# Hybrid decoder layer on 8 cores: where the last five of the sample's state updates are placed

## The diff under test

In the second half, updates 11 and 12 leave the z_b stage, which then has none. They take the two places in the y_b stage (behind columns 1 and 5) that 13 and 14 had. Updates 13, 14 and 15 are made on TensorE behind columns 1, 3 and 6 of the g_a products. On VectorE 13 and 14 come between the y_b and the y_a columns, and 15 behind column 3 of y_a.

```diff
-S_GB, S_ZB, S_WB, S_GA = {3: 10}, {1: 11, 5: 12}, {1: 13, 5: 14}, {3: 15}
+S_GB, S_ZB, S_WB, S_GA = {3: 10}, {}, {1: 11, 5: 12}, {1: 13, 3: 14, 6: 15}
...
             else:
+                s_out(S_GA[1])
                 s_out(S_GA[3])
             for c in range(8):
...
                 if hf == 0:
                     for j in {1: [2], 3: [3, 4, 5], 4: [6], 5: [7]}.get(c, []):
                         h_comp(1, j)
+                elif c == 3:
+                    s_out(S_GA[6])
```

## The program it belongs to

```python
h = rmsnorm(x, g_pre)
q, k, v, z_a, r, glu_in, z_b, g_a, g_b = split(h @ w_in)
# branch A: gated linear attention with a state S per head (128 x 256)
S_new = exp(b_last)[..., None] * S + einsum('bshk,bshv->bhkv', k_dec, v)   # sample: 16 sequences per core
y_a = (rmsnorm(o) * silu(z_a)) @ W_a_out
# branch B: causal convolution
y_b = (silu(layernorm(conv(u))) * silu(z_b)) @ W_b_out
x = x + (sigmoid(g_a) * y_a + sigmoid(g_b) * y_b) @ W_o
x = x + sigmoid(x @ W_pg) * (p @ W_pe)
y = rmsnorm(x)                      # out: y, S_new, conv rows, for prompt and sample
```

## Where the time went without the edit

| what | value |
|---|---|
| time, median of 3 runs | 867.9 us |
| the profiled execution's own time | 867.6 us |
| its span, slowest core (core 1) | 866.5 us |
| spans of the cores | 862.8 to 866.5 us |
| TensorE busy | 833.9 us, 96% |
| VectorE busy | 507.5 us, 59% |
| ScalarE busy | 403.0 us, 47% |
| chain that ended last, TensorE's share | 90% |

### Its profile

The page is one execution under the profiler, slowest core; times in us unless marked ns, Lnnn a source line. Parts: engine busy times, 40 slices in busy tenths (PEclk is TensorE's granted clock), DMA queues, the critical chain, the costliest instruction groups (busy, mean ns, idle before and its releaser), DMA issues.

```text
span 866.5 us, 17040 instructions; the slowest of 8 cores (862.8 to 866.5 us)
## 1 busy us (share of the span) xinstructions
PE 833.9 (96%) x5832; PEld 478.8 (55%) x5832; DVE 507.5 (59%) x836; ACT 403.0 (47%) x820; POOL 224.5 (26%) x369
## 2 busy tenths in 40 slices
PE   4899999999999999999999999999999899999995
PEld 1446667777765666664444454466664344444542
DVE  3669304766548534574598692177783865326568
ACT  2476444556658405432357644366675740220243
POOL 2510105555320202110175001155542000010045
PEclk9999999999999999999999999999999999999998
DMA  8876633566575898959535969676859469974004
GB/s 210 162 127 98 102 66 55 99 118 111 102 119 87 141 200 164 208 143 204 83 122 144 170 169 192 161 138 106 151 95 184 85 163 196 217 121 98 1 35 161
DMA packets 52151, 114.91 MB, mean 133 GB/s; under 512 B 26002, under 2 KB 30226, under 8 KB 45923
## 3 DMA queue, kind: packets, MB, share of 16 engines
q0 software_dynamic: 17872, 63.49, 46.7%
q1 hardware_dynamic: 34196, 50.35, 19.5%
HBM read 145.96 MB, written 19.65 MB: 191 GB/s over the span
## 4 chain that ended last, share of the span: by engine, by line
PE 90%; DVE 3%; issue 2%; ACT 2%; DMA 2%; POOL 0%; SPq 0%; DVEq 0%; ACTq 0%; POOLq 0%
PE ps L322 49%; PE ps L345 19%; PE ps L333 6%; PE ps L425 5%; PE pst L372 3%; PE ps L724 2%; DMA xa<-x_p 2%; PE ps L578 1%; PE ps L450 1%; PE ps L598 1%; PE ps L597 1%; DVE S0f L1049 0%; PE ps L354 0%; PE ps L628 0%; PE ps L396 0%
## 5 line engine op out<-in xcount | busy, mean ns | idle before, releaser
L322 PE MATMUL ps<-hA,slab 128*128 128x384 bf16 (+1 forms) x1344 | 211.5, 317 | 2.1 <-ACT zr L925 1.4
L322 PE MATMUL ps<-hB,slab 128*128 128x512 bf16 x896 | 200.0, 381 | 2.5 <-DVE S0f L1049 2.5
L322 PEld LDWEIGHTS ps<-hA,slab 128*128 128x128 bf16 x1344 | 129.9, 98 | 76.7 <-issue 3.8
L322 PEld LDWEIGHTS ps<-hB,slab 128*128 128x128 bf16 x896 | 87.5, 98 | 104.2 <-issue 5.8
L1319 POOL DMA_DIRECT2D slab<-wslab x48 | 28.7, 601 | 304.9 <-PE ps L322 186.2
L1395 POOL DMA_DIRECT2D rep<-ur x128 | 67.2, 561 | 91.3 <-DVE ur L1149 47.5
L1147 DVE TENSOR_TENSOR ur<-sg,ps 128x384 bf16<-128x384 bf16 (+2 forms) x40 | 23.3, 582 | 83.6 <-PE ps L322 83.6
L345 PE MATMUL ps<-slab,x1T 128*128 128x512 bf16 x256 | 58.5, 379 | 0.0
L322 PE MATMUL ps<-za,slab 128*128 128x384 bf16 (+2 forms) x320 | 58.3, 342 | 0.0
L345 PE MATMUL ps<-slab,mT 128*128 128x512 bf16 x256 | 57.5, 379 | 0.2 <-DVE mT L1272 0.2
L333 PE MATMUL ps<-cv,slab 128*128 128x384 bf16 (+2 forms) x320 | 57.2, 337 | 0.0
(11 more groups left out here) (187 smaller groups left out, 1332.8 us busy)
## 6 DMA issues: line engine op xcount, KB each, us to landing
slab<-wslab POOLq DMA_DIRECT2D x48, 1024.0 KB, 13.9
xt<-x_p SPq DMA_DIRECT2D x16, 512.0 KB, 11.5
S0f<-sgla SPq DMA_DIRECT2D x16, 512.0 KB, 6.8
gss<-S0f SPq DMA_DIRECT2D x16, 512.0 KB, 4.6
y_p<-xt SPq DMA_DIRECT2D x15, 512.0 KB, 2.6
xa<-x_p SPq DMA_DIRECT2D x8, 512.0 KB, 15.5
S0b<-sgla POOLq DMA_DIRECT2D x16, 256.0 KB, 8.1
xb<-x_p SPq DMA_DIRECT2D x8, 512.0 KB, 15.3
```

Source lines behind the costliest of these rows:

```text
L322: ins = pe.matmul(p[:, 0:n], lhsT=sl[:, k * 512 + off:k * 512 + off + 128], rhs=src[:, k, c0:c0 + n], start=(k == 0), stop=(k == 7))
```

## Measured

About level: a run takes 0.36% less time than it did.

The kernel after takes 863.91 us (median of 5 runs, 863.77 to 864.21) where the kernel before takes 867.65 us (median of 5, 865.84 to 868.35): a ratio of 0.9964, 95% interval 0.9952 to 0.9976. That is 3.7 us less. All times and ratios in this document are of executions in which neither die as a whole ran slow, which leaves out 8 of 44 later executions of the kernel before and 2 of 10 (903 and 990 us) of the third experiment. The cores' spans in the profiled execution are 860.9 to 862.8 us; before they were 862.8 to 866.5 us.

The account below looks back on a forecast made before the run. It took TensorE to bound the second half: 867.9 - 2.5 (wait) - 1.5 (clock dip) + 0.6 (new wait) = 864.5 us, or 866 if the dip turns up elsewhere; predicted 864.7 us, range 862.8 to 867.0.

Parts of the forecast that it names:

- the last link: In z_b TensorE waits 2.53 us for update 11's two PSUM banks, held until VectorE reaches it late; the wait goes.
- The clock dip: Behind the z_b wait core 1 ran at clock 0.50 for 3 us; another 1.5 us gained, if it hangs on the wait.
- The new wait at y_b: At the start of y_b TensorE waits for VectorE's last z_b column: 0.3 to 0.8 us new, 0.6 in the sum.
- the dip turned up elsewhere: Case where the clock dip comes at another place than behind the z_b wait: the time is then 866 us.
- the starting value: Time of the kernel before from which the sum subtracts and adds its terms: 867.9 us.
- The way to the other side: Update 15 some 21 us later delays its store and four loads; first W_pg products wait 4 to 5 us: 869 us.
- VectorE would empty the banks at once in y_b and g_a: In y_b and g_a VectorE is idle most of the time, so it should empty the moved updates' banks at once.
- a moved update gains nothing by itself: From z_b to the end TensorE waits for almost nothing, so moving an update gains nothing; only a wait that goes counts.

Follow-up runs that it names:

- the third experiment: Kernel before, both updates still in z_b, but VectorE makes update 11 behind its z_b column 0 instead of column 1: 866.60 us, ratio 0.9991.

## Afterwards

### Why the prediction came true, and which step of it was incomplete

**The main cause: TensorE no longer waits for VectorE in z_b.** Before, TensorE stood still for 2.53 us in the second half's z_b stage, on all eight cores, until VectorE had emptied the two PSUM banks of state update 11. With both updates out of the stage the wait is 0, and 0.30 us has come at the start of y_b: 2.2 us gained on every core. With update 11 alone put back at its old place, the wait is 2.5 us again and the time 867.4 us, as before the change (ratio 0.9999, 0.9988 to 1.0009).

**Why the wait was there: the prediction named the last link only.** It said that the banks of update 11 were held too long, because VectorE reached the update late. That is where TensorE stood, but not what bounds the stage. When VectorE took update 11 one column earlier, with both updates still in z_b, those banks were free in time, and a wait of 2.36 us came up five groups of products behind update 12, at the banks of update 12; the time was 866.6 us. VectorE is the bound: each z_b column costs it about 3.1 us (two operations of 1.2 us and one of 0.7) against 3.45 us of TensorE, so it is ahead by only 0.35 us a column, it starts late, behind the statistics, and an update takes 1.8 to 1.9 us of it. What gained was taking work off VectorE. With one update in z_b and its banks back in time, TensorE still stood 1.8 us at y_b, and the time was 865.4 us. The two theories, late banks and too much work, were both half of it: one update at column 1 keeps the full wait, because the banks come back late, and two updates with early banks keep it, because of the work. Of the kernels run, only the one with no update in the stage is rid of both.

**The clock dip was rightly put down to the wait.** The prediction counted 1.5 us for a stretch of core 1 at a granted clock of 0.50 right behind the wait, "if the dip hangs on the wait". One profiled execution had shown it, on one core, so counting it in full was a bet on how often it comes. Of 36 later executions of the kernel before, 27 had at least one core with a mean clock of 0.994 or less, where nearly all others have 0.996; their median time is 867.66 us, and that of the 9 without such a core is 866.25 us. (With 0.995 counted as low it is 29 and 7, with medians of 867.64 and 866.25 us.) In the 5 executions of the kernel after, at 863.91 us, no core record is that low; one of 40 is at 0.995, on a core that was not the slowest. So the 3.7 us split into 866.25 - 863.91 = 2.3 us for the wait, which the metric always paid, and 1.4 us for the dip, which it paid in three executions of four because it takes the slowest core. The mean clock doesn't say where in an execution the dip lay; the profiles do, and there it is behind this wait. With 2.1 us of idle time put ahead of y_b in the kernel after and nothing moved, six of eight cores dipped in the profile and the time went to 867.8 us. The Trainium skill, page "TensorE: Matmul & The Clock Gate", section "Part 1: The HAM clock gate", says that a monitor sets the gate to half or full clock "based on how busy the PE has been recently". These runs agree: in the seven profiles, leaving out the first 30 us, the granted clock is at half only behind this wait, on 11 cores, and at the end of the kernel, where TensorE has no products left. The page also says that the monitor runs free of the kernel, so that the moment of a change differs from run to run; here the core with the low mean clock differs from execution to execution of the kernel before, and 9 of the 36 have none.

**Lengths of the wait and times side by side.** They bear out both parts:

| kernel | longest TensorE wait in z_b and up to y_b | time |
|---|---|---|
| after | 0.3 us | 863.9 us |
| update 11 alone behind column 5 | 1.0 us | 864.8 us |
| update 11 alone behind column 1, VectorE early | 1.8 us | 865.4 us |
| both in z_b, VectorE early | 2.4 us | 866.6 us |
| update 11 alone behind column 1 | 2.5 us | 867.4 us |
| before | 2.5 us | 867.7 us |
| after, idle time added | 2.4 us | 867.8 us |

From 0.3 to 1.8 us of wait the median time rises by the wait itself (1.5 and 1.5 us), and the profiles of these three kernels show no dip in this stretch on any of 24 cores. That doesn't make 1.8 us safe: 2 of the 10 executions of that kernel had a core with a low mean clock and took 868.35 and 870.58 us. They were not profiled, and 870.58 us is more than one dip of this size costs, so their cause is open. From 1.8 to 2.4 or 2.5 us the median rises by 1.2 to 2.4 us for 0.6 to 0.7 us of wait, and in the four profiles with such a wait 11 of 32 cores dip.

**The new wait at y_b: the size held, the reason only in part.** The prediction allowed 0.3 to 0.8 us, because VectorE's last z_b column ended only 0.4 us before y_b began and VectorE could not move up by more than its two updates (1.66 us each). The wait is 0.29 or 0.30 us on every core. Core 0, which had no dip, shows the step cleanly; its rows before and then after:

```profile
702.86 1.28 DVE L1238 TENSOR_TENSOR cv<-cv,zr 128x1024 bf16<-128x1024 bf16 x2
704.58 7.07 PE L333 MATMUL ps<-cv,slab 128*128 128x512 bf16 x32
...
700.32 0.69 DVE L1238 TENSOR_TENSOR cv<-cv,zr 128x1024 bf16<-128x1024 bf16 x1 [0.78 <-ACT zr L925]
701.37 7.07 PE L333 MATMUL ps<-cv,slab 128*128 128x512 bf16 x32 [0.29 <-DVE cv L1238]
```

VectorE's end of z_b moved up by 3.1 us (704.14 to 701.01). Two updates with their `kdpad` are worth 3.7 us, but a wait of 0.78 us for ScalarE's silu, which was not in the sum, has come ahead of the last column. On core 1 the end moved up by 4.5 us (706.12 to 701.63), more than the prediction allowed, since behind the dip VectorE had also waited 0.83 and 0.73 us for ScalarE (0.17 us on core 0). So it was in part luck that the wait fell on the lower edge of what was allowed.

Of the 0.8 us between the predicted 864.7 and the measured 863.9 us, this term (0.6 us in the sum) is 0.3 us, 0.2 us had been added to the sum in case the dip turned up elsewhere, and 0.25 us is the starting value: the prediction started from 867.9 us, and the median of five executions is 867.65.

**The way to the other side didn't open.** It needed the store of state 15 to take 11.6 us and the four loads behind it (`pT`, `wpe` and the last two weight slabs) more than 35 us. The 11.6 us were GpSimd's wait before the change; the store itself, issued at 751.29 us, took 10.4 us. The update did come 20 us later (VectorE at 770.06 us instead of 749.56), but the store was down 3.3 us after its issue: the core's DMA engines were 1% busy in the 5 us ahead of it, where they had been busy throughout before the change. That this is why the store was faster is likely, but no run tests it. The loads had 41 us until their use, and TensorE shows no wait for them.

**That VectorE would empty the banks at once in y_b and g_a did not hold for update 14.** On core 1 its products end at 745.34 us and VectorE starts on it at 748.39, because the old state had not been loaded yet. The banks were held 3 us longer and no product waited for them; the other four updates there were taken within 0.3 us.

**That a moved update gains nothing by itself held.** The updates' products take 0.43 us of TensorE each, wherever they are; only the wait and what hung on it went.

### What to carry to other kernels

When an engine waits for a bank, look behind the wait: move the return of the bank and see where the wait comes up again. If it does, the engine that empties the banks may be short of time in that stage. If its timeline shows no idle time up to the place where the wait comes up again, work has to leave the stage, to one where that engine is idle (here y_b and g_a, where VectorE in y_b has 1 us free behind every 0.7 us of work). And on many cores with the time of the slowest as the metric, a wait of a few us can cost more than its length, because a clock dip on any one core counts in full; compare executions with and without the dip before putting a price on the wait.

### What the runs showed of the hardware that was not expected

- The same wait takes the clock with very different odds. With 2.5 us of wait in z_b, 37 of 288 core records have the low mean clock (36 executions of the kernel before; 44 with 0.995 counted); with 2.4 us at the start of y_b it is 69 of 96 (12 executions of the kernel with idle time added, 0.995 or less), and six of eight cores in its profile. The stretches ahead of the two waits are dense products at full clock in both. What makes the difference stays open.
- A dip cost 6.83 - 5.34 = 1.5 us behind the wait in z_b, where the clock had already fallen before TensorE started again (0.93 over 686 to 689 us on core 1, then 0.50), and 8.75 - 7.07 = 1.7 us at the start of y_b. There the clock was 0.50 over 702 to 704 us on core 0, 0.68 over 704 to 706 us and full behind that.
- The record of the clock can't be relied on in the first 30 us. It reads 1.00 throughout on core 1 of the kernel before, but eight equal small products take 1.01 us behind a wait of 4.76 us and 0.61 us a little later:

```profile
20.66 1.01 PE L372 MATMUL pst<-con,ha 128*128 128x128 bf16 x8 [4.76 <-DVE hA L1012]
...
29.13 0.61 PE L372 MATMUL pst<-con,ha 128*128 128x128 bf16 x8 [1.16 <-DVE hA L1012]
```

- The load of a sample state can take 22 us. In the kernel after, VectorE stood 8.37 us for state 14, whose load had been issued at 726.18 us and was down at 748.4, 22 us later; the median of these 16 loads is 12.5 us on its page and 6.8 us on the page of the kernel before. Weight slabs and rows of x were being loaded meanwhile; no run tests which of them, if any, held it up. The timeline of core 1 after, VectorE and then SyncE's issue of that load:

```profile
748.39 1.65 DVE L1049 SCALAR_TENSOR_TENSOR S0f<-S0f,Ebl,ps 128x256 f32<-128x256 f32 x4 [8.37 <-DMA S0f<-sgla]
...
726.18 0.43 SPq L1521 DMA_DIRECT2D S0f<-sgla  x1
```

It cost nothing, since VectorE had only y_a ahead of it and caught up by 761 us, but it is a limit for moving updates closer together in these stages.
